# Sums over partitions as a rounded and a low part, with two fp32r products each

**Profiler page.** How to read it: one execution, slowest core, us unless ns; L and a number is a source line. 1 busy time by engine, 2 the same in 40 slices (tenths; PEclk the granted TensorE clock), 3 DMA queues, 4 the chain that set the end, 5 groups by cost and what they waited for, 6 DMA issues and landing times.

```text
span 2337.4 us, 31813 instructions
## 1 busy us (share of the span) xinstructions
PE 2261.6 (97%) x11791; PEld 1904.5 (81%) x11801; DVE 1608.4 (69%) x1843; ACT 1128.8 (48%) x1312; POOL 99.4 (4%) x145
## 2 busy tenths in 40 slices
PE   7999999999999999999999999999999998999998
PEld 6887877887788787788788789988878888998887
DVE  6876886876776687766665667675566556857555
ACT  4344554444444455544444474654454447565433
POOL 1000031000000103000000000000000000000000
PEclk8999988999999999999999999999999999999999
DMA  9985533886688453566565554356556555334653
GB/s 321 338 309 183 173 121 131 305 309 222 209 286 269 153 181 126 168 219 217 169 198 183 176 150 139 109 196 197 181 175 203 183 189 150 127 109 162 205 190 108
DMA packets 323522, 452.24 MB, mean 193 GB/s; under 512 B 31590, under 2 KB 269032, under 8 KB 323432
## 3 DMA queue, kind: packets, MB, share of 16 engines
q1 hardware_dynamic: 320456, 440.98, 57.4%
q0 software_dynamic: 2704, 8.99, 1.1%
q10 hardware_dynamic: 272, 1.05, 0.1%
HBM read 449.92 MB, written 1.05 MB: 193 GB/s over the span
## 4 chain that ended last, share of the span: by engine, by line
PE 86%; DVE 8%; ACT 3%; issue 2%; DMA 0%; POOL 0%; SPq 0%; DVEq 0%; ACTq 0%
PE ps L598 20%; PE ps L600 20%; PE ps L599 20%; PE ps L591 4%; PE ps L592 4%; PE ps L593 4%; DVE wlo L1909 2%; PE ps L761 1%; PE ps L1158 1%; PE ps L910 1%; PE ps L743 1%; PE ps L744 1%; PE ps L746 1%; PE ps L688 1%; PE ps L1018 1%
## 5 line engine op out<-in xcount | busy, mean ns | idle before, releaser
L1909 DVE TENSOR_TENSOR wlo<-raw,whi 128x2048 fp32r<-128x2048 f32 (+1 forms) x348 | 791.6, 2278 | 352.5 <-ACT whi L1299 349.2
L1299 ACT ACTIVATE whi<-raw 128x2048 fp32r<-128x2048 f32 x346 | 660.0, 1910 | 293.1 <-PE ps L600 238.9
L598 PE MATMUL ps<-whi,xl 128*128 128x512 f32 x1472 | 591.5, 402 | 0.0
L600 PE MATMUL ps<-whi,xh 128*128 128x512 f32 x1472 | 574.1, 390 | 0.0
L599 PE MATMUL ps<-wlo,xh 128*128 128x512 f32 x1472 | 573.9, 390 | 0.0
L598 PEld LDWEIGHTS ps<-whi,xl 128*128 128x128 f32 x1472 | 276.6, 188 | 61.2 <-issue 4.3
L600 PEld LDWEIGHTS ps<-whi,xh 128*128 128x128 f32 x1472 | 276.4, 188 | 59.9
L599 PEld LDWEIGHTS ps<-wlo,xh 128*128 128x128 f32 x1472 | 276.8, 188 | 58.3 <-issue 4.3
L591 PE MATMUL ps<-xl,whi 128*128 128x256 f32 x864 | 251.6, 291 | 7.6 <-DVE wlo L1909 7.6
L598 PE MATMUL ps<-whi,hidl 128*128 128x512 f32 x640 | 251.9, 394 | 0.0
L600 PE MATMUL ps<-whi,hidh 128*128 128x512 f32 x640 | 249.2, 389 | 0.0
(11 more groups left out here) (406 smaller groups left out, 2551.7 us busy)
## 6 DMA issues: line engine op xcount, KB each, us to landing
raw<-in_ffn_w_in_dram SPq DMA_DIRECT2D x176, 512.0 KB
arena<-in_ada_w_dram SPq DMA_DIRECT2D x144, 512.0 KB, 6.0
raw<-in_w_in_dram SPq DMA_DIRECT2D x54, 1024.0 KB
raw<-in_ffn_w_out_dram SPq DMA_DIRECT2D x44, 1024.0 KB
raw<-in_w_ffn_gate_dram SPq DMA_DIRECT2D x88, 512.0 KB
raw<-in_w_ffn_up_dram SPq DMA_DIRECT2D x88, 512.0 KB
raw<-in_w_ffn_down_dram SPq DMA_DIRECT2D x44, 1024.0 KB
raw<-in_w_out_dram SPq DMA_DIRECT2D x16, 1024.0 KB
```

What stands on the lines that cost most here:

```text
L598: pe.matmul(o, al, wh, start=start, stop=False, **kw)
L600: return pe.matmul(o, ah, wh, start=False, stop=stop, **kw)
L1299: act.activation(whi[:, k % 3, :], raw[:, k % 3, :], ACT.Copy).then_inc(hi_done, 1)
L1909: tt(a[0], a[1], a[2].bitcast(F32), ALU.subtract).then_inc(lo_done, 1)
```

**Starting point.**

- median of 3 runs: 2337.99 us (2335.66 to 2340.73)
- the profiled execution: 2339.15 us, its span 2337.4 us
- mean granted TensorE clock: 0.980 of full speed
- busy: PE, VectorE (DVE), ScalarE (ACT): 97%, 69%, 48%
- PE's share of the chain that ended last: 86%
- the f32 matmul of a sum of `acc` (L688): 52 records (two for each sum), 592 ns each
- of a sum of `accg` (L700): 12 records, 592 ns each
- ScalarE's copy of 128x512 to fp32r (L1460): 599 ns mean
- VectorE's subtraction of 128x512 (L2101): 691 ns mean
- the same for a unit of 128x2048 (L1299, L1909): 1910 ns, 2278 ns mean

**Reference program.**

```python
for l in range(DEPTH):
    mod = cond @ ada_w[l] + ada_b[l]
    sh1, sc1, g1, sh2, sc2, g2, sh3, sc3, g3 = jnp.split(mod, N_MOD, axis=-1)
    hn = _modulate(_rms_norm(h, norm_g[l, 0]), sh1, sc1)
    h = h + 0.5 * g1[:, None, :] * _swiglu(hn, ffn1_w_in[l], ffn1_w_out[l])
    hn = _modulate(_rms_norm(h, norm_g[l, 1]), sh2, sc2)
    z = hn @ w_in[l]
    ...
    o_d = _forgetting_attention(qd, kd, vd, log_f)
    mixed = jnp.concatenate([o_a, o_b, o_c, o_d], axis=-1)
    h = h + g2[:, None, :] * (mixed @ w_out[l])
    hn = _modulate(_rms_norm(h, norm_g[l, 2]), sh3, sc3)
    h = h + 0.5 * g3[:, None, :] * _swiglu(hn, ffn2_w_in[l], ffn2_w_out[l])
...
def _modulate(xn, shift, scale):
    return xn * (1 + scale[:, None, :]) + shift[:, None, :]
```

**Change tried.** Each sum of `acc` or `accg` is made from two fp32r products in place of one f32 matmul. ScalarE copies the 512 columns to `upper_row` (fp32r), VectorE subtracts that from the columns into `lower_row` (fp32r), and TensorE multiplies the ones, now fp32r, by the low and then by the rounded part. There is one `upper_row` and one `lower_row`, so that the copy for a sum waits until the products of the sum before are done. In the mix part each sum stands one or more blocks of products later than before. The cumulative sums of the forget gate move from a tile of their own to the free rows of `zt["f"]`, selection rows are read from the identity matrix with stride 0 instead of `sel`, the mask of the second stack is made in `amask`, and the arena shrinks by 1028 columns.

```diff
--- before.py
+++ after.py
@@ -94,3 +94,3 @@
         ones_col = sb("ones_col", [P, 2])
-        ones_row = sb("ones_row", [P, P])
+        ones_row = sb("ones_row", [P, P], F32R)
         zerow = sb("zerow", [P, P], BF16)
@@ -119,3 +119,5 @@
         lnr = sb("lnr", [P, 4, 2])
-        ARENA = 14912
+        upper_row = sb("upper_row", [P, 512], F32R)
+        lower_row = sb("lower_row", [P, 512], F32R)
+        ARENA = 13884
         arena = sb("arena", [P, ARENA])
@@ -159,4 +161,2 @@
         S0 = c1(4, 384)
-        gcum = c1(2, S)
-        sel = c1(4, P)
         c1.at = ARENA - 1024
@@ -186,3 +186,3 @@
         AT = c2(12, P)
-        wmask = c2(384)
+        wmask = amask
         dist = c2(384)
@@ -217,2 +217,4 @@
         ones_ready = sem("ones_ready")
+        acc_upper, acc_lower, gate_upper, gate_lower = sem("acc_upper"), sem("acc_lower"), sem("gate_upper"), sem("gate_lower")
+        rows_ready = sem("rows_ready")
         setup_turned, setup_kept = sem("setup_turned"), sem("setup_kept")
@@ -564,2 +566,3 @@
         zt = {n: Z[:, i, :] for n, i in zi.items()}
+        gsum, gneg = zt["f"][:, S:2 * S], zt["f"][:, 0:S]
         zca = Z[:, zi["ca"]:zi["ca"] + 2, :].rearrange("p a n -> p (a n)")
@@ -585,2 +588,5 @@
 
+        def parts_summed(m, q):
+            return SUMS[m] - 4 + q
+
         @block.tensor
@@ -684,7 +690,6 @@
 
-                if q == 0:
-                    pe.wait_ge(adam_used, ADAM[m + 1] + 2)
+                pe.wait_ge(acc_lower, parts_summed(m, q) + 1)
                 pe.wait_ge(mod_read, SUMS[m] + q)
-                pe.matmul(ps[:, sumb(m), :], ones_row[:, :], acc[:, 512 * q:512 * q + 512], start=True,
-                          stop=True).then_inc(mod_summed, 1)
+                pe.matmul(ps[:, sumb(m), :], ones_row[:, :], lower_row[:, :], start=True, stop=False)
+                pe.matmul(ps[:, sumb(m), :], ones_row[:, :], upper_row[:, :], start=False, stop=True).then_inc(mod_summed, 1)
 
@@ -693,10 +698,9 @@
                 e = GATED.index(n)
-                if q == 0:
-                    pe.wait_ge(adag_used, KC * (e + 1) + 1)
-                    if n < 5:
-                        pe.wait_ge(mod_read, SUMS[n + 2])
-                else:
+                pe.wait_ge(gate_lower, 2 * e + q + 1)
+                if q == 0 and n < 5:
+                    pe.wait_ge(mod_read, SUMS[n + 2])
+                if q:
                     pe.wait_ge(gate0_read, 2 * e + q)
-                pe.matmul(ps[:, MB, :], ones_row[:, :], accg[:, 512 * q:512 * q + 512], start=True,
-                          stop=True).then_inc(gate0_summed, 1)
+                pe.matmul(ps[:, MB, :], ones_row[:, :], lower_row[:, :], start=True, stop=False)
+                pe.matmul(ps[:, MB, :], ones_row[:, :], upper_row[:, :], start=False, stop=True).then_inc(gate0_summed, 1)
 
@@ -918,5 +922,5 @@
                             o, keys = out_of[qb](h), P * (qb + 1)
-                            pe.matmul(o, gcum[0:4, 0, qb * P:qb * P + P], sel[0:4, h, 0:1].to_broadcast([4, keys]), start=False,
+                            pe.matmul(o, gsum[0:4, qb * P:qb * P + P], ident[0:4, h:h + 1].to_broadcast([4, keys]), start=False,
                                       stop=True, skip_group_check=True)
-                            last = pe.matmul(o, sel[0:4, h, 0:P], gcum[0:4, 1, 0:keys], start=False, stop=True,
+                            last = pe.matmul(o, ident[0:4, h:h + 1].to_broadcast([4, P]), gneg[0:4, 0:keys], start=False, stop=True,
                                              skip_group_check=True)
@@ -1231,3 +1235,2 @@
                 pe.wait_ge(z_copied[0], l * NZ[0] + 11)
-                modulation(m, 0)
 
@@ -1244,9 +1247,10 @@
                 project(0, 1).then_inc(unit_used, 1)
-                modulation(m, 1)
+                modulation(m, 0)
                 project(1, 1).then_inc(unit_used, 1)
-                modulation(m, 2)
+                modulation(m, 1)
                 pe.wait_ge(s["o"], seq(L, OUTS, 3))
                 project(2, 0)
-                modulation(m, 3)
+                modulation(m, 2)
                 project(2, 1).then_inc(unit_used, 1)
+                modulation(m, 3)
                 pe.wait_ge(s["o"], seq(L, OUTS, 4))
@@ -1436,2 +1440,21 @@
 
+            def upper_sum(m, q):
+
+                if q == 0:
+                    act.wait_ge(adam_used, ADAM[m + 1] + 2)
+                else:
+                    act.wait_ge(mod_summed, SUMS[m] + q)
+                act.activation(upper_row[:, :], acc[:, 512 * q:512 * q + 512], ACT.Copy).then_inc(acc_upper, 1)
+
+            def upper_gate(n, q):
+
+                if q == 0:
+                    act.wait_ge(adag_used, KC * (GATED.index(n) + 1) + 1)
+                    if n < 5:
+                        act.wait_ge(mod_summed, SUMS[n + 2])
+                else:
+                    act.wait_ge(gate0_summed, 2 * GATED.index(n) + q)
+                act.activation(upper_row[:, :], accg[:, 512 * q:512 * q + 512],
+                               ACT.Copy).then_inc(gate_upper, 1)
+
             def gate0(n, q):
@@ -1480,2 +1503,4 @@
                 k = k0 + 3 * g
+                if m:
+                    upper_sum(m, 0)
                 hi(L, k + 4)
@@ -1485,3 +1510,5 @@
                     summed(m, 0)
+                    upper_sum(m, 1)
                     summed(m, 1)
+                    upper_sum(m, 2)
                 upper(g)
@@ -1489,3 +1516,7 @@
                 sigmoid(g + 1, 0)
+                if m:
+                    upper_sum(m, 3)
                 sigmoid(g + 1, 1, k + 3)
+                if m:
+                    upper_sum(m, 4)
                 hi(L, k + 6)
@@ -1495,2 +1526,3 @@
                     summed(m, 4)
+                    upper_sum(m, 5)
                     if n == 0:
@@ -1498,2 +1530,4 @@
                     summed(m, 5)
+                if n in GATED:
+                    upper_gate(n, 0)
                 hi(L, k + 7)
@@ -1501,2 +1535,3 @@
                     gate0(n, 0)
+                    upper_gate(n, 1)
                     gate0(n, 1)
@@ -1751,9 +1787,12 @@
                 act.activation(xo(6, 8), ps[:, PVB, :], ACT.Copy).then_inc(s["outh"], 1)
-                summed(m, 0)
                 hi(L, k0 + 14)
-                summed(m, 1)
+                summed(m, 0)
+                upper_sum(m, 1)
                 act.wait_ge(s["cy"], 2 * l + 1)
                 act.activation(zt["cg"], zt["ca"], ACT.Sigmoid).then_inc(s["cexp"], 1)
+                summed(m, 1)
+                upper_sum(m, 2)
                 act.wait_ge(s["cy"], 2 * l + 2)
                 act.activation(xo(2, 4), zt["ca"], ACT.Copy).then_inc(s["outh"], 1)
+                upper_sum(m, 3)
                 hi(L, k0 + 15)
@@ -1778,3 +1817,2 @@
             dve.memset(ones_col[:, :], 1.0)
-            dve.memset(ones_row[:, :], 1.0)
             dve.memset(epsc[:, :], EPS)
@@ -1805,2 +1843,3 @@
             ts(minus[:, :], ident[:, :], -1.0, None, ALU.mult).then_inc(minus_ready, 1)
+            ts(ones_row[:, :], ident[:, :], 0.0, 1.0, ALU.mult, ALU.add).then_inc(rows_ready, 1)
             def ada_first(i):
@@ -1868,4 +1907,2 @@
                 tt(lbt[:, 1, :], b1, lbt[:, 4, :], ALU.subtract).then_inc(s["lam"], 1)
-                tt(sel[0:4, :, :], ident[0:4, 0:4].unsqueeze(2).to_broadcast([4, 4, P]),
-                   ident[0:4, 0:4].unsqueeze(2).to_broadcast([4, 4, P]), ALU.mult)
 
@@ -2079,2 +2116,12 @@
 
+            def lower_sum(m, q):
+
+                dve.wait_ge(acc_upper, parts_summed(m, q) + 1)
+                tt(lower_row[:, :], acc[:, 512 * q:512 * q + 512], upper_row[:, :].bitcast(F32), ALU.subtract).then_inc(acc_lower, 1)
+
+            def lower_gate(n, q):
+
+                dve.wait_ge(gate_upper, 2 * GATED.index(n) + q + 1)
+                tt(lower_row[:, :], accg[:, 512 * q:512 * q + 512], upper_row[:, :].bitcast(F32), ALU.subtract).then_inc(gate_lower, 1)
+
             def ffn(L, n, j, k0):
@@ -2082,2 +2129,6 @@
 
+                def sums(*qs):
+                    for q in qs if m else ():
+                        lower_sum(m, q)
+
                 def product(g, a):
@@ -2143,3 +2194,5 @@
                 k = k0 + 3 * g
+                sums(0)
                 lo(L, k + 4)
+                sums(1, 2)
                 lower(g)
@@ -2151,2 +2204,3 @@
                     summed(m, 2)
+                sums(3)
                 product(g + 1, 1)
@@ -2154,2 +2208,3 @@
                     summed(m, 3)
+                sums(4)
                 lo(L, k + 6)
@@ -2159,3 +2214,8 @@
                     level_masks(1)
+                sums(5)
+                if n in GATED:
+                    lower_gate(n, 0)
                 lo(L, k + 7)
+                if n in GATED:
+                    lower_gate(n, 1)
                 lower(g + 1)
@@ -2320,3 +2380,3 @@
                     seg = slice((b % 2) * P, (b % 2) * P + P)
```

(26 more changed lines are left out.)

**Forecast.** TensorE, busy for 97% of the span, was taken as the bound. Three FFN parts at +0.3 us, two mix parts at +2.7 and gates at nothing sum to +6.3 us, less a little absorbed: 2343.5 us, between 2335 and 2350.

**Outcome.** About level: a run takes 0.35% more time than it did.

| | before | after |
|---|---|---|
| median of 20 runs | 2338.18 us (2332.59 to 2343.55) | 2346.60 us (2340.43 to 2350.75) |
| the profiled execution: its span | 2337.4 us | 2344.9 us |
| mean granted TensorE clock | 0.980 | 0.980 |

The ratio is 1.0035, with a 95% interval of 1.0028 to 1.0043: slower by 8.2 us (6.5 to 10.1).

A forecast was written before the change was run, and what follows sets the result against it.

The forecast's parts named there:

- a wait of some 3 us at the second sum: Mix part: the second low part stands behind a unit's splitting ending at 385.01; TensorE wants it about 383.4, waits some 3 us.
- VectorE's reading of the convolution's mean: Mix part: the first low part stands before the convolution's mean, which starts about 1 us later than at 374.13.
- another microsecond at the third sum: Mix part: about 1 us more of waiting follows at the third sum.
- the terms it names, 3 + 1 - 1.6: Each mix part: some 3 us waited at the second sum, about 1 us at the third, 1.6 us saved by four sums.
- The price of a sum: On TensorE: 0.86 us for the f32 sum, 0.46 us as two fp32r products, 0.40 less for each of 32 sums.
- The FFN parts: Waits of over 2 us at the fourth sum and half a microsecond at the sixth against 2.4 saved: +0.3 us each, three parts.
- The gate sums: Gates: 0.8 us saved and 0.8 us waited at the second, so nothing.
- the mix parts' term: Waits at the second and third sums against 1.6 us saved by four sums: net +2.7 us for each of two parts.
- FFN and gate terms: Net +0.3 us for each of three FFN parts, and nothing for the gates.
- The strongest way to the other side: Vector engines have slack enough at these places, most of 12.8 us stays saved, time 2328 us; chance of faster 0.17.
- the 12.8 us: TensorE's whole saving over the kernel: 0.40 us less for each of 32 sums.

**Why it came out slower, and where the prediction held.**

**The main cause: the order of the vector engines' work at the end of the two mix parts.** With those eight sums alone made as before, the kernel took 2338.05 us (ratio 0.9997, 0.9983 to 1.0011); with them alone changed, 2346.79 us (1.0052, 1.0036 to 1.0068); with all of the new work kept and three pairs of operations exchanged, 2334.39 us (0.9995, 0.9983 to 1.0007). Each mix part's end is about 5 us longer by three steps, less what the cheaper sums save, and the other parts of the first stack came out about 2 us shorter. Of the exchanges the three together are shown by the time. One alone, the second sum's low part ahead of the splitting of a unit, gave 2342.67 us (1.0024, 1.0012 to 1.0036), which is not clear of the changed kernel's 1.0035 (1.0028 to 1.0043).

The first step is a wait. The end of the first mix part, after the change (timeline: start us, us, engine, line, instruction, idle time before it and who ended it):

```profile
380.46 0.62 ACT L1447 ACTIVATE upper_row<-arena 128x512 fp32r<-128x512 f32 x1
...
381.36 2.28 DVE L1946 TENSOR_TENSOR wlo<-raw,whi 128x2048 fp32r<-128x2048 f32 x1
...
383.56 0.68 DVE L2120 TENSOR_TENSOR lower_row<-arena,upper_row 128x512 fp32r<-128x512 f32 x1
...
384.30 0.80 PE L693 MATMUL ps<-lower_row,ones_row 128*128 128x512 f32 x1 [3.05 <-DVE lower_row L2120]
...
384.89 0.63 PE L694 MATMUL ps<-upper_row,ones_row 128*128 128x512 f32 x1
...
387.02 0.63 PE L605 MATMUL ps<-wlo,xh 128*128 128x512 f32 x1
...
387.45 0.51 PE L606 MATMUL ps<-whi,xh 128*128 128x512 f32 x1
...
387.80 0.39 PE L604 MATMUL ps<-whi,xl 128*128 128x512 f32 x1
```

The rounded part for the second sum is ready at 381.08, but VectorE then splits a unit until 383.64 and only then makes the low part, so TensorE stands still from 381.25 to 384.30. The prediction had this right: it forecast a wait of some 3 us at the second sum, behind the splitting of a unit, and the trace shows 3.05 us. With the low part ahead of the splitting 0.8 us of it stayed, and a wait of 1.3 us came at the third sum. The prediction also had right that VectorE's reading of the convolution's mean comes about 1 us later. TensorE waits 0.9 us for what follows from it, and its sum of the squares starts 2.50 us after the first values of the last attention, in place of 1.52. The prediction had another microsecond at the third sum, which isn't there: the low part is ready at 388.51, and TensorE, slowed by then, comes to it at 389.18. With 13 unread products in place of the second sum's wait, and so with the clock up, it waits 0.3 us there.

The second step was not in the prediction. After standing still TensorE works at the lower level of its clock, 1.2 GHz: the products from 384.89 to 387.45 start 0.43 us apart and those from 387.80 on 0.23 us. By windows:

```profile
366.00:381.00 15.00, 13.39 (x75) 10.73 (x73) 6.74 (x11) 9.40 (x12) 0.00 (x0) 1.00 0.23 71
381.00:384.00 3.00, 0.25 (x2) 0.00 (x0) 3.00 (x3) 1.99 (x3) 0.00 (x0) 1.00 0.00 0
384.00:388.00 4.00, 3.70 (x9) 2.98 (x10) 1.62 (x4) 1.63 (x3) 0.00 (x0) 0.57 0.75 232
388.00:399.00 11.00, 10.46 (x46) 8.26 (x44) 7.76 (x10) 3.54 (x5) 3.20 (x2) 1.00 0.19 56
```

TensorE is busy for 0.25 of 3 us, and the clock granted to the next 4 us is 0.57. The eight steps from 384.30 to 387.80 take 3.50 us; at 0.23 us each they would take 1.84. With 13 unread products put in place of the wait the sum started as late as before (12.6 us after the values in both), the granted clock stayed at 1.00, the same eight steps took 1.97 us, and the part's last product ended 1.0 us earlier. So the low clock takes 1.5 us here, of which 1.0 us reaches the end of the part. The time of that kernel, 2344.44 us (1.0031, 1.0014 to 1.0049), is not clear of the changed kernel's. The Trainium skill, TensorE: Matmul & The Clock Gate, What's actually happening, says that the throttled state is the default and that activity releases it; the trace agrees, with 1.00 before the idle stretch, 0.57 after it and 1.00 again once products follow without a gap.

The third step was missed too. The fourth sum stands one block of products later than before, and its reading with it, and VectorE still has a unit's low part and the residual to do before the next part can start:

```profile
393.04 0.69 DVE L2074 SCALAR_TENSOR_TENSOR gain<-ps,gain 128x512 f32<-128x512 f32 x1 [1.84 <-PE ps L694]
...
393.65 2.28 DVE L1946 TENSOR_TENSOR wlo<-raw,whi 128x2048 fp32r<-128x2048 f32 x1
...
395.85 0.68 DVE L1964 TENSOR_TENSOR sq<-ps,gate 128x512 f32<-128x512 f32 x1
```

Before, the reading started at 388.82, the low part at 389.43 and the residual at 392.95, after 1.23 us of idle time in which it waited for TensorE; now it has no such slack:

```profile
392.95 0.69 DVE L1927 TENSOR_TENSOR sq<-ps,gate 128x512 f32<-128x512 f32 x1 [1.23 <-PE ps L600]
```

The next part's first transpose comes 3.20 us after the last product in place of 1.80. That is 1.4 us in each mix part. Moving the f32 sums to the new places, with no new work, brought the same 3.20 us, so the place makes this step and not the copies. The order makes it too: with the last unit's low part ahead of the reading of the third sum and the fourth sum as late as after the change, it was 1.80 us again. Its price in time is not clear of the noise (1.0008, 0.9996 to 1.0019, with the places alone changed). The prediction gave the later places no price and no reason for that.

Behind this longer wait the clock is low for longer too, which the prediction had at nothing as well. In the FFN part behind the first mix part the granted clock is 0.54 over 401 to 405 us and 0.60 over 405 to 409 after the change; with the mix parts' sums as before it is 0.64 and 1.00 there, and the part takes 198.22 us in place of 199.28 with the same work. So some 1.1 us more of the mix parts' loss stand in the part behind. The second mix part shows no such loss in this trace (192.24 us against 192.45).

Together: from the last attention's first values to the last product +3.83 us, to the next part +1.40; ahead of the values one f32 sum less (-0.86) and 0.76 us more, 0.7 us of it a wait for ScalarE. That is 5.1 us in each mix part where the prediction had 2.7 (and the terms it names, 3 + 1 - 1.6, come to 2.4).

**The price of a sum** came out as forecast. The prediction said 0.86 us for the f32 matmul and 0.46 for two fp32r products. After:

```profile
377.90 0.39 PE L693 MATMUL ps<-lower_row,ones_row 128*128 128x512 f32 x1
...
378.13 0.39 PE L694 MATMUL ps<-upper_row,ones_row 128*128 128x512 f32 x1
...
378.36 0.39 PE L604 MATMUL ps<-whi,xl 128*128 128x512 f32 x1
```

The next product starts 0.46 us after the sum does.

**The FFN parts** were forecast at +0.3 us each, by a wait of over 2 us at the fourth sum and half a microsecond at the sixth. Measured is 1.4 us at the fourth sum of each, and 1.3 us at the sixth in the first FFN part alone, so that the parts came out at +0.1 (from the product at 147.01 on), -0.3 and -0.8 us. The -0.3 holds the low clock that the mix part ahead left behind: with the mix parts' sums as before that part is 1.4 us shorter than before the change. The mechanism was right, a low part made after the reading of the sum before it; its size was taken too large for two of the three.

**The gate sums** were forecast to give nothing, 0.8 us saved and 0.8 us waited. TensorE waits for none of them. The FFN part that has only gate sums is 1.0 us shorter after the change, and 0.8 us with the mix parts' sums as before.

**The sum and the direction.** Forecast were +6.3 us, less what is absorbed, and 2343.5 us in a range of 2335 to 2350; measured were 2346.6 us, 8.2 us above before. Worked out again from the traces, the mix parts' ends and the other parts of the first stack give 2 x 5.1 - 2.1 = +8.1 us. That this meets the 8.2 us so closely is luck in part: the two traces differ by 7.5 us in all, with 2.0 us at a place that the change does not touch and with several microseconds each way in the middles of the mix parts.

So direction and range held, and the main cause, low parts that come late at the end of the mix parts, was forecast with its first wait. But the mix parts' term was mis-sized (2.7 us for 5.1), as the low clock and the later places were left out, and FFN and gate terms forecast at +0.9 us came out at -2.1. The two errors have opposite signs, which is why 2343.5 us came as near as it did.

The strongest way to the other side was that the vector engines have slack enough, so that most of the 12.8 us stays saved and the time is 2328 us. It is true of the gate sums alone. With the order exchanged in the mix parts TensorE still waited 2.7 us for low parts in each of them, and the kernel took 2334.39 us, as long as before the change (0.9995, 0.9983 to 1.0007).

**What to carry to other kernels.**

A cheaper form of an operation on the bottleneck engine can carry new links through other engines, and what these cost is settled by the operation that stands ahead of them in program order: TensorE waited 3.05 us for a 0.68 us subtraction behind a 2.28 us splitting, and 0.8 us with the subtraction ahead. But then a new wait of 1.3 us came at the next sum, so follow the chain to the end of the stage before counting the gain. Price an idle stretch of TensorE with what the clock takes after it: 1.5 us behind the 3.05 us here, and nothing behind the 0.8 us. When a sum moves later at the end of a stage, follow its reader into the next stage: idle time there (here 1.23 us) is what slack there is.

**What the runs showed of the hardware.**

The middle of a mix part can differ by several microseconds between two executions. Around the f32 products with four rows in the scores of the forget attention, the granted clock falls in some executions earlier than in others, though TensorE is busy all the time. Windows of the same stretch, before and then after:

```profile
346.00:350.00 4.00, 4.00 (x14) 3.34 (x13) 3.93 (x7) 0.63 (x1) 0.00 (x0) 0.50 0.14 18
350.00:354.00 4.00, 4.00 (x15) 3.53 (x14) 1.42 (x4) 0.00 (x0) 0.00 (x0) 0.50 0.99 395
```

```profile
346.00:350.00 4.00, 3.94 (x25) 3.25 (x24) 3.86 (x6) 0.63 (x1) 0.00 (x0) 1.00 0.00 0
350.00:354.00 4.00, 4.00 (x13) 2.92 (x12) 3.76 (x9) 0.00 (x0) 0.00 (x0) 0.52 0.60 187
```

Pairs of these products with 256 columns start 0.85 us apart before (346.01 and 346.86) and 0.44 us apart after (347.08 and 347.52). From the first products of the scores (342.24 before, 343.49 after) to one product of the convolution behind them (359.52 and 357.33) it is 3.4 us shorter after the change. With 0.9 us more that the part is shorter ahead of them, this is why the first mix part shows only +0.71 us in this pair of traces though its end lost as much as the second's. The change itself rewrote these four-row products, but two kernels in which they are the same differ alike: with the mix parts' sums as before they run from 345.35 to the next product at 355.45, 10.1 us, and with those f32 sums moved to the later places from 340.86 to 348.06, 7.2 us. In the trace of the latter the whole part is 6.1 us shorter than before and the span is 2328.4 us, while its median is 2337.74. What sets the moment of the fall stays open. The 20 runs before spread over 11 us; how much of that is this stretch no run shows. So a difference of one pair of traces in such a stretch need not be the change's. The ends of the mix parts repeat: 22.94 to 22.96 us in both parts before and with those parts' sums as before, 26.8 us in both after and with those sums alone changed.
